# Splitting the input frames before they are normalised, in one step of a streaming encoder layer

## The edit

The frames are split as they land, multiplied by their gain alone. The factor of each frame (the inverse root mean square, r) is applied where a product leaves its bank. For the keys of the attention, which have a norm of their own, it is never applied; their epsilon is scaled instead. The first unit is now gk 0. Its two jobs run together, tile by tile of features. The sums of squares have the frames as the stationary side and one column of ones. The unit gl is gone: its 16 columns, padded to 32, are multiplied in plain float32, with feature tiles in four groups of 32 output partitions, and the gate product after it sums the four groups. Units k 1 and k 3 have their rest computed by GpSimd. The order of jobs in stage a is another, the gate's steps are cut into more parts, and the loads of the frames are issued by two engines with the first unit between them. The evacuations of the values and gates in later stages take the factor as their scale.

```diff
-    [("gl", 0), ("gk", 0), ("gk", 1), ("k", 0), ("gq", 0), ("k", 1), ("gq", 1), ("k", 2), ("k", 3)] + [("q", i) for i in range(4)],
+    [("gk", 0), ("gk", 1), ("gq", 0), ("gq", 1)] + [("k", i) for i in range(4)] + [("q", i) for i in range(4)],
...
-POOL_UNITS = [UNITS.index(unit) for unit in (("wa", 1), ("wa", 3), ("wo", 2), ("pq", 2))]
+POOL_UNITS = [UNITS.index(unit) for unit in (("k", 1), ("k", 3), ("wa", 1), ("wa", 3), ("wo", 2), ("pq", 2))]
...
+def load_first_unit(sp, S, n):
+    landed = (S["w_first"], S["w_in"][0])[n]
+    sp.dma_start(S["w_raw"][0][:, W_HALF[n]], S["w_all"][:, 0, W_HALF[n]]).then_inc(landed, 16)
...
+def first_jobs(nc, pe, S, ks, cols):
+
+    wh, wl = weights_of(S, 0)
+    for k in ks:
+        wait_weights(pe, S, 0, k)
+        pe.wait_ge(S["x_split"], k + 1)
+        for j in range(2):
+            w = slice(j * P, (j + 1) * P)
+            for f, c in enumerate(cols):
+                ins = product3(nc, job_bank(S, j)[:, f, 0:HALF], wh[:, k, w], wl[:, k, w], S["x_hi"][:, k, c],
+                               S["x_lo"][:, k, c], k == 0, k == KT - 1)
+            if k == KT - 1:
+                ins.then_inc(S["job_done"], 1)
...
-    unit("gl", 0)
-    unit("gk", 0, ([("gate", 0)], [("gate_exp", 0)]))
-    unit("gk", 1, ([("gate_log", 0)], [("gate_sum", 0)]))
-    unit("k", 0, ([("decay", 0)],))
-    unit("gq", 0)
-    unit("k", 1, ([("gq_turn", 0), ("levels_exp", 0)],))
-    unit("gq", 1)
-    unit("k", 2, ([("gq_turn", 1), ("k_roots", 0)], [("levels", 0), ("k_rows", 0)]))
-    unit("k", 3, ([("turn_k", 0)], [("turn_k", 1)]))
+    order += [("evac", job_of("gk", 0, n)) for n in range(2)] + [("r_gates", 0)]
+    unit("gk", 1, ([("x_own", 0), ("gate", 0), ("scalars", 0)], [("gate", 1), ("gate_exp", 0)]))
+    unit("gq", 0, ([("gate_ln", 0)],))
+    unit("gq", 1, ([("gq_turn", 0), ("gate_log", 0)],))
+    unit("k", 0, ([("gq_turn", 1), ("gate_sum", 0)], [("gate_sum", 1)]))
+    unit("k", 1, ([("gate_sum", 2)], [("gate_sum", 3)]))
+    unit("k", 2, ([("decay", 0)], [("levels_exp", 0), ("k_roots", 0)]))
+    unit("k", 3, ([("levels", 0), ("k_rows", 0)], [("turn_k", 0), ("turn_k", 1)]))
...
-    sq, rsin = tmp[:, 0:TOK], tmp[:, 4 * TOK:5 * TOK]
+    sq, r_past = tmp[:, 0:TOK], tmp[:, 4 * TOK:5 * TOK]
...
+            frames(0)
+            load_first_unit(sp, S, 0)
+            frames(2)
+            frames(4)
+            load_first_unit(sp, S, 1)
+            frames(6)
             load_unit(sp, S, 1)
             sp.dma_start(ca[:, :], A["const_a"]).then_inc(S["ca_in"], 16)
             load_unit(sp, S, 2)
             load_unit(sp, S, N_RAW)
+            load_unit(sp, S, N_RAW + 1)
...
+            for k in range(KT):
+                if k not in SQUARED_BY_ACT:
+                    pool.wait_ge(S["x_in"][k], 16)
+                    nc.gpsimd.tensor_tensor(x_sq[:, k, :], kT[:, k, :], kT[:, k, :], ALU.mult).then_inc(S["x_squared"], 1)
...
+            act.dma_start(S["gains"][:, :], A["gains"]).then_inc(S["g_in"], 16)
+            for k in (1, 3, 5, 7):
+                act.dma_start(kT[:, k, :], A["xT"][:, k * TOK:(k + 1) * TOK]).then_inc(S["x_in"][k], 16)
+            act.wait_ge(S["d_init"], 2)
+            nc.scalar.activation(S["r"][:, 0:1], S["eps"][:, 0:1], ACT.Sqrt).then_inc(S["x_root"], 1)
+            act.wait_ge(S["g_in"], 16)
             for k in range(KT):
...
-                if k >= 4:
-                    act.wait_ge(S["n_sum"], k - 3)
-                nc.scalar.activation(tmp[:, (k % 4) * TOK:(k % 4 + 1) * TOK], kT[:, k, :], ACT.Square).then_inc(S["n_sq"], 1)
-            split_hi(nc, act, S, 0)
-            act.wait_ge(S["d_init"], 2)
-            act.wait_ge(S["n_sum"], KT)
-            nc.scalar.activation(halves(rsin), aux[0][:, :, 0:HALF], ACT.Sqrt, bias=S["eps"][:, 0:1],
-                                 scale=1.0 / D).then_inc(S["n_root"], 1)
-            for k in range(KT):
-                act.wait_ge(S["n_x"], k + 1)
-                nc.scalar.activation(S["x_hi"][:, k, :], kT[:, k, :], ACT.Copy).then_inc(S["x_hi_done"], 1)
-            nc.scalar.activation(S["xo_hi"][:, :, :], kT[:, :, 0:OWN], ACT.Copy).then_inc(S["x_hi_done"], 1)
+                nc.scalar.activation(S["x_hi"][:, k, :], kT[:, k, :], ACT.Copy, scale=x_gain[:, k:k + 1]).then_inc(S["x_hi_done"], 1)
+                if k == 0:
+                    split_hi(nc, act, S, 0, [0])
+                if k == 3:
+                    split_hi(nc, act, S, 0, [1])
+            for k in SQUARED_BY_ACT:
+                nc.scalar.activation(x_sq[:, k, :], kT[:, k, :], ACT.Square).then_inc(S["x_squared"], 1)
+            act.wait_ge(S["x_products"], 1)
+            nc.scalar.activation(S["r"][:, 0:TILES], sum_bank, ACT.Sqrt, bias=S["eps"][:, 0:1], scale=1.0 / D).then_inc(S["x_root"], 1)
+            split_hi(nc, act, S, 1)
+
+            def r_gates(_):
+                act.wait_ge(S["x_products"], 2)
+                nc.scalar.activation(halves(glr), gl_bank[:, :, 0:HALF], ACT.Copy).then_inc(S["x_root"], 1)
+
+            def x_own(_):
+                act.wait_ge(S["r_in"], TILES + 3)
+                act.wait_ge(S["x_hi_done"], KT)
+                nc.scalar.activation(S["xo_hi"][:, :, :], S["x_hi"][:, :, 0:OWN].bitcast(F32), ACT.Copy).then_inc(S["xo_split"], 1)
+                act.wait_ge(S["x_split"], KT)
+                nc.scalar.activation(S["xo_lo"][:, :, :], S["x_lo"][:, :, 0:OWN].bitcast(F32), ACT.Copy).then_inc(S["xo_split"], 1)
...
+                    nc.scalar.activation(W["gq_rows"][0:OWN, i, :], bank[0:OWN, 0, 0:UC], ACT.Copy,
+                                         scale=S["r"][0:OWN, R_QUERY:R_QUERY + 1]).then_inc(done, 1)
...
-                nc.scalar.activation(W["k_ss"][:, :].rearrange("p (t c) -> p t c", t=TILES), sums(b), ACT.Sqrt, bias=S["eps"][:, 0:1],
-                                     scale=1.0 / HD).then_inc(S["k_root"], 1)
+                k_ss = W["k_ss"][:, :].rearrange("p (t c) -> p t c", t=TILES)
+                for t in range(TILES):
+                    ins = nc.scalar.activation(k_ss[:, t, :], sums(b)[:, t, :], ACT.Sqrt, bias=S["r"][:, R_EPS + t:R_EPS + t + 1],
+                                               scale=1.0 / HD)
+                ins.then_inc(S["k_root"], 1)
...
+            dve.wait_ge(S["g_in"], 16)
+            for k in range(KT):
+                dve.wait_ge(S["x_hi_done"], k + 1)
+                nc.vector.scalar_tensor_tensor(out=S["x_lo"][:, k, :], in0=kT[:, k, :], scalar=x_gain[:, k:k + 1],
+                                               in1=S["x_hi"][:, k, :].bitcast(F32), op0=ALU.mult,
+                                               op1=ALU.subtract).then_inc(S["x_split"], 1)
+                if k == 0:
+                    split_lo(nc, dve, S, 0, parts=[0])
+                if k == 3:
+                    split_lo(nc, dve, S, 0, parts=[1])
...
+            nc.vector.tensor_tensor(gl_w, gl_w, bcast(x_gain, 2, RANKS), ALU.mult).then_inc(S["r_in"], 1)
+            dve.wait_ge(S["x_root"], 2)
+            steps.did(nc.vector.reciprocal(S["r"][:, 0:TILES], S["r"][:, 0:TILES]))
             steps.settle(dve)
-
-            for k in range(KT + 1):
-                if k < KT:
-                    nc.vector.scalar_tensor_tensor(out=kT[:, k, :], in0=kT[:, k, :], scalar=S["gains"][:, G_N1 + k:G_N1 + k + 1],
-                                                   in1=rsin, op0=ALU.mult, op1=ALU.mult).then_inc(S["n_x"], 1)
-                if k % 2:
-                    dve.wait_ge(S["x_hi_done"], k)
-                    nc.vector.tensor_tensor(S["x_lo"][:, k - 1, :], kT[:, k - 1, :], S["x_hi"][:, k - 1, :].bitcast(F32),
-                                            ALU.subtract).then_inc(S["x_split"][0], 1)
+            for t in range(TILES):
+                nc.vector.tensor_scalar(W["r_wide"][:, t, :], S["ones"][:, :], S["r"][:, t:t + 1], None,
+                                        ALU.mult).then_inc(S["r_in"], 1)
+
+            dve.wait_ge(S["x_products"], 1)
+            nc.vector.tensor_scalar(S["r"][:, R_EPS:R_EPS + TILES], sum_bank, EPS / D, EPS * EPS, ALU.mult, ALU.add).then_inc(S["r_in"], 1)
+            nc.vector.tensor_scalar(S["r"][:, R_QUERY:R_QUERY + 1], S["r"][:, 0:1], float(P) ** -0.5, None, ALU.mult).then_inc(S["r_in"], 1)
+            split_lo(nc, dve, S, 1)
+            dve.wait_ge(S["ca_in"], 16)
+            dve.wait_ge(S["x_products"], 3)
+            steps.did(nc.vector.tensor_tensor(r_past, row_of, ca[:, A_PAST:A_PAST + TOK], ALU.mult))
+            steps.settle(dve)
+
+            def r_gates(_):
+                dve.wait_ge(S["x_root"], 3)
+                nc.vector.tensor_tensor(glr, glr, row_of, ALU.mult).then_inc(S["r_in"], 1)
...
+                if u not in POOL_UNITS:
+                    split_lo(nc, dve, S, u)
...
-                                            halves(ca[:, A_PAST:A_PAST + TOK]), ALU.mult).then_inc(S["evac"][j % 2], 1)
...
```

(132 more changed lines are left out.)

88 lines of the change are left out of this document (37 added, 51 removed).

## The program it belongs to

```python
def _rms(x, gain):
    y = x * rsqrt(mean(x * x, axis=-1, keepdims=True) + EPS)
    return y * gain

xn = _rms(x, norm1_g)                               # frames x 1024
dq, dk, dv, gq, gk, gv, glr, gr, ga, gb = split_cols(xn @ w_in)   # glr: 16 columns only
q = rope(_rms(dq per head, qk_norm_g[0]));  k = rope(_rms(dk per head, qk_norm_g[1]))
log_a = log_sigmoid(glr @ gla_w_gate2 + gla_b_gate) / 16          # decay of the gated linear attention
h = x + W_out(sigmoid(ga) * (diff_attn(q, k, dv) W_a) + sigmoid(gb) * (norm(gla(gq, gk, gv, log_a)) * silu(gr)) W_b)
y = h + peer(_rms(h, norm2_g))                      # 16384 experts, 128 picks for each frame
```

## Where the time went without the edit

| what | value |
|---|---|
| time, median of 3 runs | 673.86 us (672.85 to 685.14) |
| profiled execution, its own time | 672.49 us |
| span of the page (slowest core, core 4) | 670.6 us |
| spans of the 8 cores | 665.1 to 670.6 us |
| mean granted TensorE clock, by core | 0.912 to 0.925 |
| busy TensorE / VectorE / ScalarE / GpSimd | 543.2 / 393.3 / 273.2 / 134.3 us |
| 40 slices, TensorE busy, in tenths | 6299939999879999986899875897979775676864 |
| 40 slices, VectorE busy, in tenths | 0850966468742222255767775666977859577543 |
| 40 slices, granted clock, in tenths | 9677978999969999997799898769989899989799 |
| 40 slices, transfers busy, in tenths | 8630134445651322147655759599999999999993 |

### One profiled run, no edit

The page is one execution under the profiler, slowest core; times in us unless marked ns, Lnnn a source line. Parts: engine busy times, 40 slices in busy tenths (PEclk is TensorE's granted clock), DMA queues, the critical chain, the costliest instruction groups (busy, mean ns, idle before and its releaser), DMA issues. The chain is left out here.

```text
span 670.6 us, 8667 instructions; the slowest of 8 cores (665.1 to 670.6 us)
## 1 busy us (share of the span) xinstructions
PE 543.2 (81%) x3226; PEld 403.8 (60%) x3226; DVE 393.3 (59%) x793; ACT 273.2 (41%) x509; POOL 134.3 (20%) x117
## 2 busy tenths in 40 slices
PE   6299939999879999986899875897979775676864
PEld 4288939998879989685789875553524321121211
DVE  0850966468742222255767775666977859577543
ACT  3444542447233211164669645755433323131311
POOL 2220000011200000006000540523335242433320
PEclk9677978999969999997799898769989899989799
DMA  8630134445651322147655759599999999999993
GB/s 253 222 93 34 65 94 142 157 127 179 184 175 64 125 81 79 64 126 273 221 201 208 280 209 307 221 309 344 339 332 345 335 337 340 338 337 336 328 342 142
DMA packets 24663, 145.64 MB, mean 217 GB/s; under 512 B 4396, under 2 KB 4940, under 8 KB 8108
## 3 DMA queue, kind: packets, MB, share of 16 engines
q0 software_dynamic: 11424, 78.18, 34.9%
q1 hardware_dynamic: 13196, 66.89, 29.4%
HBM read 141.52 MB, written 1.44 MB: 213 GB/s over the span
## 5 line engine op out<-in xcount | busy, mean ns | idle before, releaser
L1742 PE MATMUL bank<-d_uv,d_act 128*72 128x512 f32 x288 | 145.7, 642 | 43.4 <-ACT d_act L1543 43.2
L223 DVE TENSOR_TENSOR w_lo<-all_w_all_raw,w_hi 128x1024 fp32r<-128x1024 f32 x94 | 120.1, 1324 | 90.9 <-ACT w_hi L212 90.8
L1675 DVE SCALAR_TENSOR_TENSOR d_uv<-d_uv,d_xl 128x1024 f32<-128x1024 f32 x72 | 87.5, 1219 | 61.1 <-DMA d_uv<-in_uv,d_expert 60.9
L1742 PEld LDWEIGHTS bank<-d_uv,d_act 128*72 128x72 f32 x288 | 39.8, 152 | 130.0 <-ACT d_act L1543 72.6
L1478 POOL DMA_INDIRECT d_uv<-in_uv,d_expert x72 | 81.2, 1127 | 142.9 <-PE bank L1742 100.4
L212 ACT ACTIVATE w_hi<-all_w_all_raw 128x1024 fp32r<-128x1024 f32 x102 | 101.4, 1048 | 18.8 <-DMA all_w_all_raw<-in_w_all 12.9
L254 PE MATMUL bank<-gla_x_hi,w_hi 128*128 128x256 f32 x208 | 64.4, 310 | 24.3 <-DVE gla_x_lo L615 11.4
L254 PE MATMUL bank<-w_hi,gla_x_hi 128*128 128x256 f32 x256 | 74.3, 290 | 3.1 <-ACT mix_v_area L968 3.1
L256 PE MATMUL bank<-w_hi,gla_x_lo 128*128 128x256 f32 x256 | 73.4, 287 | 0.0
L255 PE MATMUL bank<-w_lo,gla_x_hi 128*128 128x256 f32 x256 | 73.3, 287 | 0.0
L1533 ACT ACTIVATE d_gelu<-d_dot 128x1 f32<-128x1 f32 x72 | 14.6, 203 | 139.9 <-DVE d_uv L1675 139.6
(11 more groups left out here) (287 smaller groups left out, 911.2 us busy)
## 6 DMA issues: line engine op xcount, KB each, us to landing
all_w_all_raw<-in_w_all SPq DMA_DIRECT2D x51, 1024.0 KB, 6.4
mix_kT<-in_xT SPq DMA_DIRECT2D x8, 256.0 KB, 7.7
all_scratch<-mix_kT SPq DMA_DIRECT2D x32, 64.0 KB, 2.7
all_scratch<-k_scales POOLq DMA_DIRECT2D x16, 128.0 KB, 6.0
d_w_raw_d<-in_w_all SPq DMA_DIRECT2D x2, 1024.0 KB, 13.4
a_const_a<-in_const_a SPq DMA_DIRECT2D x1, 1369.5 KB, 16.8
d_uv<-in_uv,d_expert POOLq DMA_INDIRECT x72
c_ck<-in_ckT SPq DMA_DIRECT2D x1, 1024.0 KB, 9.4
```

Source lines behind the costliest of these rows:

```text
L223: engine.tensor_tensor(S["w_lo"][slot][:, c], S["w_raw"][buf][:, c], S["w_hi"][slot][:, c].bitcast(F32), ALU.subtract).then_inc(S[RESTS_AT ...
L1675: nc.vector.scalar_tensor_tensor(out=W["uv"][:, e % SLOTS, 0:D], in0=W["uv"][:, e % SLOTS, 0:D], scalar=1.0, in1=W["xl"][:, g, :], op0=ALU ...
L1742: ins = nc.tensor.matmul(y_bank[rows, f, :], at, W["uv"][:, e % SLOTS, D + f * 512:D + (f + 1) * 512], start=e == 0, stop=e == items - 1)
```

## Expected

The prediction took the frames' norm to bound the kernel at the start. Gk 1 ending 23 us earlier, with the other terms about even, gave 674 - 23 = 651 us, range 640 to 664 us.

## On the chip

The kernel now needs 2.4% less time.

The changed kernel takes 656.88 us (median of 4 runs, 653.63 to 660.19), against 673.36 us for the kernel before (4 runs). The ratio is 0.9756, with a 95% interval of 0.9728 to 0.9785: 16.5 us, or 2.4%, faster. The prediction was 651 us.

What follows compares the result with a forecast made beforehand.

Steps and rivals of the forecast that it cites:

- The start is bound by the norm's chain: At the kernel's start: squares, root, 3.35 us reciprocal and scaling of the frames hold the first dense product until 27.0 us.
- TensorE starts near 7 us: At the kernel's start: with the change TensorE works while frames land, from about 7 us.
- The 96 products take 19 us: Jobs of gk 0: 96 products at an estimated 0.2 us each, for a start at a mixed clock, 19 us.
- the sums at most 7.7 us: Sums of squares at the start: 32 at 0.24 us, priced by the keys' one-column products, at most 7.7 us.
- gk 0 and the gate input end near 38 us: End of the first stretch on TensorE: products, sums, gate input and row products done near 38 us.
- Gate input and row products cost some 5 us: On TensorE before gk 1: gate input and row products together take some 5 us.
- Gk 1 ends near 51 us, 23 us earlier: End of gk 1: another 12.5 us after 38 us, near 51 us, against 74.4 us before; 23 us earlier.
- Less standing between 85 and 100 us: Gate's steps spread between more jobs: part of the 9.8 us in which TensorE stands there goes.
- slower rests on GpSimd, about even: Against the reduced standing: more factors at evacuations and GpSimd's slower rests, about even; no size given.
- The gathers move forward with the rest: End of the kernel: gathers start when the routing is known, keep transfers at 0.99 and don't swallow the gain.
- the forecast gain of 23 us: Whole kernel: the earlier end of gk 1 reaches the end in full, 674 - 23 = 651 us.

## Afterwards

### Why the prediction was right in its direction and its range, and missed some of its terms

The main cause of the gain is the order at the start: TensorE does 72 of the 96 products of gk 0 while the frames land, where its first dense product used to come at 27.0 us. The last gk job is evacuated at 58.6 us instead of 74.9 (median of the cores), 16.3 us earlier, and 14.7 us of it are still there at the first gather. With the sums of squares put before all the products, and nothing else changed, that evacuation came 10.8 us later and the span (median of the cores that kept the usual clock) grew by 7.5 us; with the splits held back behind the sums as well, by 11.7 and 9.4 us. The second part is the padded gate unit: 48 products of the same size put back for TensorE alone cost 6.1 us at gk and 3.9 us at the end (5.9 us when that run is set against the kernel before on the same chip).

The two parts were not undone together. If they add up, they make 17.8 us at gk, where 16.3 us were gained, so nothing is missing there. At the end they make 13.3 of the 18.0 us between the kernel before and the changed one, or 15.3. The rest was not tested by itself. One likely part of it: GpSimd's help with two units of weights costs the changed kernel time in stage a, and both runs with the sums ahead were spared that. From the last gk evacuation to the end of stage a they took 106.3 and 106.5 us, the changed kernel 110.2. Other candidates are the order of the later jobs, and the last part of the kernel: from the first gather to the end it took 239.8 us before and 236.7 us after, and no run isolates why.

Point by point:

- *The start is bound by the norm's chain, and the change takes it away.* Right: the two runs above, with the sums ahead of all products, lose 10.8 and 11.7 us at gk.
- *TensorE starts near 7 us.* It started at 14.3 us, since the first half unit of weights was there only at 11.9 us. It hardly mattered: TensorE then caught up with the frames, and had 72 products done at 25.9 us, when the last rest of the frames, done at 24.8 us, was just there.
- *The 96 products take 19 us, the sums at most 7.7 us, so gk 0 and the gate input end near 38 us.* This is the step that failed, by the size of two terms: they ended at 45.3 us on the slowest core. The forecast had all 96 products done at 26 us. Only 72 were done at 25.9 us; that the two times agree is luck, as TensorE started 7 us later than forecast and went faster, 0.16 us a product instead of 0.2. The other 24 were still to come behind the sums. The sums took 11.1 us (8.7 to 11.1 over the eight cores). The granted clock fell from 1.00 to a mean of 0.62 while they ran, though TensorE was busy all the time, and was 0.50, which is 1.2 GHz, for the 24 products behind them, which took 5.4 us where 24 x 0.12 = 2.9 us would do at the full clock. With 28 of the 32 sums left out, gk was done 12.0 us earlier and the span was 11.3 us shorter. The price of a sum had been read from a few products of two columns at the full clock. The 0.24 us taken there is the length of one record; a product makes two records, eight of which fill 0.9 us, so it fits a product at the full clock by luck. A long run of such products doesn't keep that clock.
- *Gate input and row products cost some 5 us.* They cost 3.0 us. The four groups of output partitions ran side by side: 32 records in 1.95 us, or 0.06 us each, where the gate products, with all 128 output partitions, took 1.89 us for 8 records of the same 256 columns, or 0.24 us each. The Trainium skill says as much on the page "TensorE: Matmul & The Clock Gate", in Part 3 on row and column tiling: small products placed in different tiles of the array run concurrently. The trace agrees, with a factor of 3.9 for four groups.
- *Gk 1 ends near 51 us, 23 us earlier.* It ended at 58.6 us (median of the cores), 16.3 us earlier. On the slowest core it ended at 61.1 us, 10.6 us over the 38 + 12.5 us of the forecast: 7.3 us from the sums and the 24 products behind them, a wait of 1.6 us for the factors at the first evacuations, and 14.2 us instead of 12.5 for gk 1, with the gate's products between its jobs.
- *Less standing between 85 and 100 us, and slower rests on GpSimd, about even.* The standing went, 9.8 us there, but 4.1 us came back from 66 to 70 us, where ScalarE does two of the gate's functions before it splits the next unit; and GpSimd's rests are a cost, not a saving: with them back on VectorE the span was 4.9 us shorter (2.9 us when set against the kernel before on the same chip), and stage a ended 5.7 us earlier. The cost lies in the cores where GpSimd took 9.0 us for such a rest: there TensorE waits 3.1 to 5.4 us for the roots of the keys' norms, against 0.3 us with the rests on VectorE. From the last gk evacuation to the end of stage a the kernel takes 110.2 us, against 108.2 before and 105.2 with those rests back.
- *The gathers move forward with the rest.* Right: they start 14.7 us earlier, and the transfers stay at 1.00 from 500 to 550 us.

So the forecast gain of 23 us was too high by the clock in and after the sums, by the 24 products that were still to come, and by a helper engine that hinders the one it is to help.

### What to carry to other kernels

A factor for each row can be taken out of the operand and applied at the evacuation, which frees the first products from the whole norm: look at what TensorE does until the last input has landed. What is squeezed in there should be priced at the pace and the clock of its own stretch. Before a second engine takes work off VectorE, read VectorE's rows in that same stretch on several cores: what it loses there may exceed what it gives away. And an experiment that shifts one stage can change how two engines meet in the next: look at the time in the middle of the kernel as well as at its end.

### What was not expected of the hardware

- **A busy TensorE can lose its clock.** 64 records of one column, each with a load of 128x128, kept TensorE and its loads busy for all 11.00 us of the window from 26 to 37 us, at a mean granted clock of 0.62, and 0.50 after it. The clock fell inside the run of them: ten records from 28 to 29 us, six from 29 to 30 us, at 0.50. With only eight of them, the products behind ran at 1.00.
- **The clock in the profile can miss a slow start.** As the first work of the kernel the 64 records took 13.8 us, 0.215 us each, where eight of them elsewhere took 0.95 us, 0.12 us each. That is the pace of 0.50, but the profile gives 1.00 for this stretch, as it does for the first 18 records of the changed kernel, which came 0.21 us apart.
- **VectorE and GpSimd hold each other up, and how much differs from core to core.** Either GpSimd's two halves took 4.75 to 4.79 us and VectorE paid 4.4 us in instructions of one column; or GpSimd took 9.03 us, and VectorE paid 4.2 us in two larger ones. In the profiled execution 4 of the 8 cores had 9.03 us (one of them 9.04), 2 had 6.9, 2 had 4.8. The four had finished stage a at 169.4 to 173.9 us, the other four at 162.4 to 168.2. The Trainium skill says on the page "SBUF — State Buffer", section "SBUF: two separate sides", that the two engines share a pair of ports by an exclusive lock, held for a whole instruction, also where a VectorE instruction has two inputs in SBUF and the GpSimd instruction reads SBUF. The trace agrees for the two larger instructions, which have two tensors in SBUF as inputs; that the small ones with one column were held up for 4.4 us fits too, as they read two tensors of one column.
